# Sparse attention on one core: TensorE transposes the newer unit's weights before it forms the older unit's value products

## The chip, the core and the metric

The kernel runs on one core of one Trainium2 chip. The metric is the device time of one execution in microseconds (us), lower is better. The engines are named as the profile names them: PE is TensorE (matmuls and transposes), PEld its weight loads, DVE is VectorE, ACT is ScalarE, POOL is GpSimd and SP the queue that issues the transfers of weights.

## What is computed

The reference is two transformer blocks over 512 tokens of width 1024, in fp32. The part that matters here is the sparse attention in the second layer of the second block (`nsa_mixer`): each query head attends in three branches, over compressed keys, over selected blocks of keys and over a sliding window, and a gate weighs the three outputs. For a block of 128 queries:

```
sc = einsum('bkgqd,bkcd->bkgqc', qn, k_cmp) * scale
p_cmp = masked_softmax(sc, cmp_end <= t)
o_cmp = einsum('bkgqc,bkcd->bkgqd', p_cmp, v_cmp)
...
o_slc = einsum('bkgqn,bkqnd->bkgqd', p_s, vs)
...
o_win = einsum('bkgqn,bknd->bkgqd', p_w, vw)
o = gb[0][..., None] * o_cmp + gb[1][..., None] * o_slc + gb[2][..., None] * o_win
```

With 512 tokens the selection keeps every block and the window covers every earlier key, so that both are plain causal attention over `(b + 1) * 128` keys for query block `b`. The compressed branch has 31 keys.

## The kernel before

The program is written per engine, one instruction stream each, and the streams meet at semaphores. It passes through stages (projections, attention, feed-forward blocks); at the end of a stage every engine waits for the others. The stage of this change is `attend_sparse` (line 2323), between the query projection and the output projection of the second layer.

The work of the stage is cut into 32 units. A unit is one pair of heads (`tile`, 8 of them) and one block of 128 queries (`b`, 0 to 3); `sparse_units` (line 2314) lists them with large and small `b` taking turns: 0, 3, 1, 2, 2, 1, 3, 0 and then 3, 0, 2, 1, 1, 2, 0, 3, twice over. A unit with `b` has 2 + 4(b + 1) blocks of 128 weights, that is 6, 10, 14 or 18.

A unit goes through six stations:

- scores on PE (`scores`, line 2355): two heads times the two long branches (1 and 2), and two small ones of branch 0 with 31 keys;
- masking and row maximum on DVE (line 2405), which frees the scores' banks, and the negated maximum (line 2410, semaphore `maxed`);
- exponentials with row sums on ACT (line 2437, semaphore `exped`);
- on DVE the reciprocal of the sums times the gates (lines 2420 to 2424) and the weighing of the exponentials (line 2428, semaphore `weighed`);
- transposes of the weighed blocks on PE (line 2388), up to four of them into one of two banks (ring `tp`), and copies of these banks to SBUF on ACT (line 2448, which frees a bank; the last one of a unit tells the semaphore `copied`);
- value products on PE (line 2377, semaphore `pv_done`), accumulated per tile; the tile's last unit ends with a drain of PE (line 2381).

All engines run the same loop `for i in range(n + 2)` (line 2358), in which the stations are shifted against each other. In step `i` PE forms the scores of branches 1 and 2 of unit `i + 1`, then the value products of unit `i - 2`, then the transposes of unit `i - 1`, and last the scores of branch 0 of unit `i + 1`:

```
if i + 1 < n:
    scores(i + 1, (1, 2))
...
if i + 1 < n:
    scores(i + 1, (0,))
```

DVE in step `i` takes all six scores of unit `i` (branches 1, 2, and 0 last), negates the maxima, and then weighs unit `i - 1`. ACT in step `i` takes the exponentials of unit `i`, and then copies the transposed blocks of unit `i - 1`. There are four banks for scores: the scores of branches 1 and 2 of a unit need the banks that DVE frees with the last scores of the unit before. Each engine works through its stream in order.

Of the kernel before, what the change touches and what calls it, by code (L numbers as in the profile page):

```python
# [29 lines left out]
P = 128  # L30
# [277 lines left out]
def two_blocks(nc, a, until=None):  # L308
    with ExitStack() as ctx:
# [3 lines left out]
        def sem(name):  # L313
            return ctx.enter_context(nc.semaphore(name))
# [31 lines left out]
        def K(name, *shape):  # L346
            if name in CONST:
                (at, n), src = CONST[name], const
            else:
                where = TABLES[name not in TABLES[0][0]][0]  # L350
                (at, n), src = where[name], tables
            v = src[:, at:at + n]
            if len(shape) == 2:
                return v.rearrange("p (a b) -> p a b", a=shape[0])
            if len(shape) == 3:
                return v.rearrange("p (a b c) -> p a b c", a=shape[0], b=shape[1])
            return v
# [5 lines left out]
        def cut(t, at, *shape):  # L363
            n = int(np.prod(shape))
            v = t[:, at:at + n]
            if len(shape) == 2:
                return v.rearrange("p (a b) -> p a b", a=shape[0])
            if len(shape) == 3:
                return v.rearrange("p (a b c) -> p a b c", a=shape[0], b=shape[1])
            return v  # L370

        ident, ones1 = K("ident"), K("ones")[:, 0:1]
# [4 lines left out]
        tp = Ring(sem, "turned", 2)  # L377
# [12 lines left out]
        turn_bank = tp.bank  # L390
# [12 lines left out]
        weighed = sem("weighed")  # L403
# [1888 lines left out]
        n_p = [cut(work, 12288, 2304), cut(work, 14592, 2304), xn.rearrange("p a b -> p (a b)")[:, 0:2304]]  # L2292
# [21 lines left out]
        def sparse_units():  # L2314

            units = []
            for g in range(0, KT, 2):
                up = g % 4 == 0
                for b in range(NB):
                    units += [(g, b if up else NB - 1 - b), (g + 1, NB - 1 - b if up else b)]  # L2320
            return units

        def attend_sparse(e, finish):


            eng = e.eng
            units = sparse_units()
            n = len(units)
# [5 lines left out]
            def at_of(b, br, hh):  # L2334

                keys = (b + 1) * P
                return hh * P if br == 0 else 2 * P + (2 * hh + br - 1) * keys

            def keys_of(b, br):
                return (b + 1) * P if br else NCMP  # L2340

            def blocks(b):
                return 2 + 4 * (b + 1)

            def scores(i, which):
                tile, b = units[i]
                kv = tile // 4
                q = slice(b * P, (b + 1) * P)
                for br in which:
                    keys = keys_of(b, br)  # L2350
                    seats = [e.give(e.S, e.sc) for _ in heads]
                    for hh, s in zip(heads, seats):
                        rows = slice(64 * hh, 64 * hh + 64)
                        k = n_kcmp[rows, kv, 0:keys] if br == 0 else n_kslc[rows, 2 * (br - 1) + kv, 0:keys]
                        eng.matmul(e.S.bank[s][:, 0:keys], (q_rot if br else q_raw)[rows, tile, q], k,  # L2355
                                   start=True, stop=True).then_inc(e.S.full[s], 1)

            for i in range(n + 2):
                par = i % 2
                if e.name == "pe":  # L2360
                    if i == 0:
                        scores(0, (1, 2, 0))
                    if i + 1 < n:
                        scores(i + 1, (1, 2))
                    if i >= 2:
                        tile, b = units[i - 2]
                        kv = tile // 4
                        if i - 2 in opens:
                            outs[tile] = e.give(e.A, e.acc)
                        eng.wait_ge(copied, e.nth(copied))  # L2370
                        for x in range(1 + 2 * (b + 1)):
                            for hh in heads:
                                br, k = (0, 0) if x == 0 else (1 + (x - 1) // (b + 1), (x - 1) % (b + 1))
                                at = at_of(b, br, hh) + k * P
                                v = n_vcmp[:, 64 * kv:64 * kv + 64] if br == 0 else \
                                    n_v[:, k, 128 * (br - 1) + 64 * kv:128 * (br - 1) + 64 * kv + 64]
                                mm = eng.matmul(e.A.bank[outs[tile]][64 * hh:64 * hh + 64, b * P:(b + 1) * P], v,  # L2377
                                                n_pt[par][:, at:at + P], start=x == 0, stop=x == 2 * (b + 1))
                        mm.then_inc(pv_done, 1)
                        if i - 2 in closes:  # L2380
                            eng.drain().then_inc(e.A.full[outs[tile]], 1)
                    if 1 <= i <= n:
                        eng.wait_ge(weighed, e.nth(weighed))
                        total = blocks(units[i - 1][1])
                        for at in range(0, total, 4):
                            t = e.give(tp, e.tp)
                            for x in range(at, min(at + 4, total)):
                                mm = eng.transpose(turn_bank[t][:, (x - at) * P:(x - at + 1) * P],  # L2388
                                                   n_p[(i - 1) % 3][:, x * P:(x + 1) * P], ident)
                            mm.then_inc(tp.full[t], 1)  # L2390
                    if i + 1 < n:
                        scores(i + 1, (0,))
                elif e.name == "dve":
                    if i < n:
# [4 lines left out]
                        for br in (1, 2, 0):  # L2399
                            keys = keys_of(b, br)  # L2400
                            mask = K("causal")[:, (3 - b) * P:4 * P] if br else K("cmp", NB, 32)[:, b, 0:NCMP]
                            for hh in heads:
                                s = e.take(e.S, e.sc)
                                at = at_of(b, br, hh)
# [25 lines left out]
                elif e.name == "act":  # L2430
                    if i < n:
                        _, b = units[i]
                        eng.wait_ge(maxed, e.nth(maxed))
                        for hh in heads:
                            for br in range(3):
                                p = n_p[i % 3][:, at_of(b, br, hh):at_of(b, br, hh) + keys_of(b, br)]
                                x = eng.activation(p, p, ACT.Exp, bias=n_neg[par][:, 2 * br + hh:2 * br + hh + 1],
                                                   accum_out=n_den[par][:, 2 * br + hh:2 * br + hh + 1])
                        x.then_inc(exped, 1)
                    if 1 <= i <= n:  # L2440
# [3 lines left out]
                        total = blocks(units[i - 1][1])  # L2444
                        for at in range(0, total, 4):
                            t = e.take(tp, e.tp)
# [21 lines left out]
        def pe_run(e):  # L2468
# [174 lines left out]
            e.stage_end("sparse_q")  # L2643
            e.use(e.duo)
            attend_sparse(e, None)
            e.use(e.single)
            e.stage_end("sparse")
# [9 lines left out]
        def act_run(e):  # L2657
# [170 lines left out]
            act.activation(gates, gates, ACT.Exp, scale=-1.0).then_inc(rooted, 1)  # L2828
            e.use(e.duo)
            attend_sparse(e, lambda t, b: act.activation(y[:, t, :], b[:, :], ACT.Copy))  # L2830
            e.use(e.single)
            e.stage_end("sparse")
# [9 lines left out]
        def dve_run(e):  # L2842
# [221 lines left out]
            for p in n_p:  # L3064
                dve.memset(p[:, 0:2 * P], 0.0)
            e.use(e.duo)
            attend_sparse(e, None)
            e.use(e.single)
            e.stage_end("sparse")
# [150 lines left out]
```

## Time and profile before

| | |
|---|---|
| time, median of 3 runs | 3918.15 us (3917.72 to 3918.2) |
| the profiled execution's own time | 3920.8 us |
| span of its instructions in the trace | 3919.0 us |
| the stage's score products (line 2355), first start | 3304.9 us |
| the stage's last value products (line 2377) | 3491.77 us, for 2.19 us |
| mean granted clock of PE over the span | 0.956 of full speed |

The table is read so: the stage lasts some 190 us of the span of 3919 us, and it has 32 units. The granted clock is a share of 2.4 GHz; it is either 1.00, which is 2.4 GHz, or 0.50, which is 1.2 GHz, and a mean in between is a mixture of the two. Rows of PE count passes: an fp32 product of scores or values is two passes, a transpose is one. In the timeline a PE row's length goes from the start of its first pass to the modelled end of its last one.

### The profile page before, as it was taken

Reading aid. Unit: us, or ns where it says so; the run is one execution under the profiler, and the core shown is the slowest. Engines: PE = TensorE matmul, PEld = TensorE weight load, DVE = VectorE, ACT = ScalarE, POOL = GpSimd, SP = SyncE. Lnnn points to the kernel's source line nnn. Section 1 sums busy time; section 2 is a strip of 40 time slices with the busy share of each in tenths; the row PEclk is TensorE's granted clock in tenths of the full one; section 3 lists DMA queues with packets and bytes.
Section 4 is the critical chain, followed back from the end, with each engine's and each line's share of the span. In section 5 each row is a group of like instructions: output and inputs, shape, how many; then the busy total and the mean of one; then the engine's idle time right before and its main releaser. Section 6 shows DMA issues by size and latency. Waiting matters only on the chain.

```text
span 3919.0 us, 49470 instructions
## 1 busy us (share of the span) xinstructions
PE 3684.9 (94%) x19084; PEld 2912.6 (74%) x19084; DVE 1884.6 (48%) x3837; ACT 1390.8 (35%) x2471; POOL 107.3 (3%) x183
## 2 busy tenths in 40 slices
PE   8979999989998999999999989999899998889999
PEld 3458975778887888777777767887788877667887
DVE  4656735566566333555555453334333344764333
ACT  1142212432233222555555543223222232863222
POOL 1100000011111000000000000000000000000000
PEclk9979999989999999999999999999799997999999
DMA  6500015426662222111111112223222221002222
GB/s 251 193 1 1 1 60 193 156 97 220 231 215 104 91 102 84 72 65 49 49 50 65 58 70 86 95 91 105 88 81 95 88 73 44 2 23 86 86 107 76
DMA packets 47299, 362.87 MB, mean 93 GB/s; under 512 B 5232, under 2 KB 5616, under 8 KB 28144
## 3 DMA queue, kind: packets, MB, share of 16 engines
q1 hardware_dynamic: 23616, 272.47, 19.0%
q0 software_dynamic: 23472, 87.50, 6.4%
q8 instruction: 142, 2.33, 0.2%
q14 instruction: 69, 0.57, 0.0%
HBM read 357.86 MB, written 2.10 MB: 92 GB/s over the span
## 4 chain that ended last, share of the span: by engine, by line
PE 84%; DVE 7%; issue 4%; ACT 3%; PEld 1%; DVEq 1%; DMA 0%; PEldq 0%; ACTq 0%; POOL 0%; SPq 0%; POOLq 0%
PE bank L793 20%; PE bank L798 20%; PE bank L799 20%; PE bank L756 5%; PE bank L1591 5%; PE bank L1925 1%; PE bank L1913 1%; PE bank L1942 1%; PE bank L2388 1%; PE bank L774 1%; PE bank L2355 1%; PE bank L1901 1%; PE bank L735 1%; DVE w_lo_sb L1210 1%; PE bank L2377 1%
## 5 line engine op out<-in xcount | busy, mean ns | idle before, releaser
L793 PE MATMUL bank<-x_hi_sb,w_hi_sb 128*128 128x512 f32 x2704 | 1089.7, 403 | 68.1 <-DVE x_lo_sb L1337 20.0
L798 PE MATMUL bank<-x_lo_sb,w_hi_sb 128*128 128x512 f32 x2704 | 1066.4, 394 | 0.0
L799 PE MATMUL bank<-x_hi_sb,w_lo_sb 128*128 128x512 f32 x2704 | 1066.1, 394 | 0.0
L793 PEld LDWEIGHTS bank<-x_hi_sb,w_hi_sb 128*128 128x128 f32 x2704 | 516.0, 191 | 213.3 <-issue 83.9
L1033 ACT ACTIVATE w_hi_sb<-slab_sb 128x1024 fp32r<-128x1024 f32 (+2 forms) x525 | 477.2, 933 | 445.7 <-PE bank L793 258.7
L1210 DVE TENSOR_TENSOR w_lo_sb<-slab_sb,w_hi_sb 128x1024 fp32r<-128x1024 f32 (+2 forms) x525 | 544.6, 1070 | 172.3 <-ACT w_hi_sb L1033 155.2
L799 PEld LDWEIGHTS bank<-x_hi_sb,w_lo_sb 128*128 128x128 f32 x2704 | 515.7, 191 | 111.1
L798 PEld LDWEIGHTS bank<-x_lo_sb,w_hi_sb 128*128 128x128 f32 x2704 | 516.9, 191 | 101.0
L1361 DVE TENSOR_TENSOR hid_sb<-silu_gate_sb,bank 128x512 f32<-128x512 f32 x110 | 75.7, 688 | 625.1 <-PE bank L799 625.1
L793 PE MATMUL bank<-hid_hi_sb,w_hi_sb 128*128 128x512 f32 x880 | 343.3, 390 | 0.0
L799 PE MATMUL bank<-hid_hi_sb,w_lo_sb 128*128 128x512 f32 x880 | 342.9, 390 | 0.0
L798 PE MATMUL bank<-hid_lo_sb,w_hi_sb 128*128 128x512 f32 x880 | 342.9, 390 | 0.0
L1117 ACT ACTIVATE hid_hi_sb<-hid_sb 128x512 f32 (+1 forms) x110 | 69.5, 632 | 588.7 <-DVE hid_sb L1361 588.7
L799 PEld LDWEIGHTS bank<-hid_hi_sb,w_lo_sb 128*128 128x128 f32 x880 | 165.4, 188 | 34.5
L793 PEld LDWEIGHTS bank<-hid_hi_sb,w_hi_sb 128*128 128x128 f32 x880 | 165.5, 188 | 34.3
L798 PEld LDWEIGHTS bank<-hid_lo_sb,w_hi_sb 128*128 128x128 f32 x880 | 165.5, 188 | 34.1
L2976 DVE SCALAR_TENSOR_TENSOR h_sb<-bank,fold_sb,h_sb 128x512 f32<-128x512 f32 x64 | 48.1, 751 | 293.3 <-PE bank L799 293.3
L1114 ACT ACTIVATE silu_gate_sb<-bank 128x512 f32<-128x512 f32 x110 | 65.7, 597 | 269.9 <-PE bank L799 269.9
L1591 PE MATMUL bank<-sq_sb 128*128 128x128 f32 x1088 | 134.6, 288 | 6.3 <-DVE sq_sb L1784 6.3
L1591 PEld LDWEIGHTS bank<-sq_sb 128*128 128x128 f32 x1088 | 131.9, 203 | 9.4 <-DVE sq_sb L1784 7.4
L756 PE MATMUL bank<-xn_sb,slab_sb 128*128 128x512 f32 x288 | 124.8, 593 | 1.3 <-issue 1.3
L1444 DVE CUSTOM_DVE_ANT_0 keep_sb<-keep_sb,tables_sb 128x1024 f32<-128x1024 f32 x104 | 122.8, 1220 | 3.8 <-DMA keep_sb<-ada 2.5
(351 smaller groups left out, 3975.3 us busy)
## 6 DMA issues: line engine op xcount, KB each, us to landing
slab_sb<-weights SPq DMA_DIRECT2D x81, 2048.0 KB, 7.7
slab_sb<-weights SPq DMA_DIRECT2D x44, 1536.0 KB, 6.4
keep_sb<-ada POOLq DMA_DIRECT2D x104, 512.0 KB, 4.8
slab_sb<-weights SPq DMA_DIRECT2D x20, 1280.0 KB, 5.9
work_sb<-ada POOLq DMA_DIRECT2D x49, 512.0 KB, 5.5
tables_sb<-ada POOLq DMA_DIRECT2D x7, 512.0 KB, 6.7
h_sb<-x SPq DMA_DIRECT2D x4, 512.0 KB, 7.2
out<-h_sb SPq DMA_DIRECT2D x8, 256.0 KB, 2.0
```

The costliest lines, as they stand in the source:

```text
L756: mm = pe.matmul(bank[s][:, 0:width], slab[i][:, k * stride + t * P:k * stride + t * P + cols], x(k), start=k == 0, stop=k == nkt - 1)
L793: mm = pe.matmul(e.A.bank[s][:, :], w_hi[p][:, w], hi, start=first, stop=False)
L798: pe.matmul(e.A.bank[s][:, :], w_hi[p][:, w], lo, start=False, stop=False)
L799: return pe.matmul(e.A.bank[s][:, :], w_lo[p][:, w], hi, start=False, stop=last)
L1033: e.eng.activation(w_hi[p][:, 0:cols], e.raw[:, quarter * cols:(quarter + 1) * cols], ACT.Copy).then_inc(w_hi_ready, 1)
L1114: act.activation(sg[:, :], bank[s][:, :], ACT.Silu).then_inc(gate_ready, 1)
L1117: act.activation(hid_hi[:, at + pair, :], hid[:, pair, :], ACT.Copy).then_inc(hid_hi_ready, 1)
L1210: dve.tensor_tensor(w_lo[p][:, 0:cols], slab[e.raw_at][:, quarter * cols:(quarter + 1) * cols], w_hi[p][:, 0:cols].bitcast(F32), ALU.subtr ...
L1361: dve.tensor_tensor(hid[:, pair, :], sg[:, :], bank[s][:, :], ALU.mult).then_inc(product_ready, 1)
L1444: dve.tensor_tensor_reduce(out=buf, in0=buf, in1=c_row, scale=1.0, scalar=0.0, op0=ALU.mult, op1=ALU.add, accum_out=mod[:, n:n + 1]).then_ ...
L1591: mm = pe.matmul(b[:, x * P:(x + 1) * P], l(x), r(x), start=n == 0, stop=n == len(prods) - 1)
L2976: lambda half, k, b: dve.scalar_tensor_tensor(out=h[:, k, :], in0=b[:, :], scalar=fold[:, n, 2, k:k + 1], in1=h[:, k, :], op0=ALU.mult, op ...
```

## The change

In each step the transposes of unit `i - 1` and the value products of unit `i - 2` change places; nothing else is touched. Line numbers behind the moved pieces shift: the transposes stand in line 2371 of the new file, the value products in line 2386.

```diff
                     if i + 1 < n:
                         scores(i + 1, (1, 2))
+                    if 1 <= i <= n:
+                        eng.wait_ge(weighed, e.nth(weighed))
+                        total = blocks(units[i - 1][1])
+                        for at in range(0, total, 4):
+                            t = e.give(tp, e.tp)
+                            for x in range(at, min(at + 4, total)):
+                                mm = eng.transpose(turn_bank[t][:, (x - at) * P:(x - at + 1) * P],
+                                                   n_p[(i - 1) % 3][:, x * P:(x + 1) * P], ident)
+                            mm.then_inc(tp.full[t], 1)
                     if i >= 2:
                         tile, b = units[i - 2]
...
                         mm.then_inc(pv_done, 1)
                         if i - 2 in closes:
                             eng.drain().then_inc(e.A.full[outs[tile]], 1)
-                    if 1 <= i <= n:
-                        eng.wait_ge(weighed, e.nth(weighed))
-                        total = blocks(units[i - 1][1])
...
                     if i + 1 < n:
                         scores(i + 1, (0,))
```

How the instructions stand on PE in steps 10 and 11, before. L2355 are scores, L2377 value products, L2388 transposes; a row counts instructions, not passes.

```order
 L2355 MATMUL bank<-keep_sb,work_sb 128x256 x4
 L2377 MATMUL bank<-work_sb,keep_sb 64x128 x18
 L2388 MATMUL bank<-const_sb,work_sb 128x128 x6
 L2355 MATMUL bank<-keep_sb,work_sb 128x31 x2
 L2355 MATMUL bank<-keep_sb,work_sb 128x256 x4
 L2377 MATMUL bank<-sq_sb,keep_sb 64x128 x6
 L2388 MATMUL bank<-const_sb,work_sb 128x128 x14
 L2355 MATMUL bank<-keep_sb,work_sb 128x31 x2
```

And the same two steps on PE with the change (L2371 are the transposes, L2386 the value products):

```order
 L2355 MATMUL bank<-keep_sb,work_sb 128x256 x4
 L2371 MATMUL bank<-const_sb,work_sb 128x128 x6
 L2386 MATMUL bank<-work_sb,keep_sb 64x128 x18
 L2355 MATMUL bank<-keep_sb,work_sb 128x31 x2
 L2355 MATMUL bank<-keep_sb,work_sb 128x256 x4
 L2371 MATMUL bank<-const_sb,work_sb 128x128 x14
 L2386 MATMUL bank<-sq_sb,keep_sb 64x128 x6
 L2355 MATMUL bank<-keep_sb,work_sb 128x31 x2
```

The value products moved from in front of the transposes to behind them; in front of the two small score products (128x31) there now stand value products.

The end of the loop on PE before, steps 30 to 33:

```order
 L2377 MATMUL bank<-work_sb,keep_sb 64x128 x10
 L2388 MATMUL bank<-const_sb,xn_sb 128x128 x14
 L2355 MATMUL bank<-keep_sb,work_sb 128x31 x2
 L2377 MATMUL bank<-sq_sb,keep_sb 64x128 x14
 L2388 MATMUL bank<-const_sb,work_sb 128x128 x6
 L2377 MATMUL bank<-work_sb,keep_sb 64x128 x6
 L2388 MATMUL bank<-const_sb,work_sb 128x128 x18
 L2377 MATMUL bank<-sq_sb,keep_sb 64x128 x18
```

And with the change:

```order
 L2371 MATMUL bank<-const_sb,xn_sb 128x128 x14
 L2386 MATMUL bank<-work_sb,keep_sb 64x128 x10
 L2355 MATMUL bank<-keep_sb,work_sb 128x31 x2
 L2371 MATMUL bank<-const_sb,work_sb 128x128 x6
 L2386 MATMUL bank<-sq_sb,keep_sb 64x128 x14
 L2371 MATMUL bank<-const_sb,work_sb 128x128 x18
 L2386 MATMUL bank<-work_sb,keep_sb 64x128 x6
 L2386 MATMUL bank<-sq_sb,keep_sb 64x128 x18
```

In the last steps no scores follow, and the last two units' value products now stand one behind the other after the last 18 transposes. The streams of DVE, ACT, POOL and SP are the same in both.

## Rows read from the trace of the kernel before

**Rows 1.** Busy time by stretch: us PE, PEld, DVE, ACT, POOL; granted clock, DMA share, GB/s.
```profile
3360.00:3400.00 40.00, 34.82 (x344) 24.60 (x342) 31.09 (x167) 33.88 (x122) 0.00 (x0) 1.00 0.01 2
3304.00:3494.00 190.00, 163.12 (x1536) 115.00 (x1536) 135.06 (x711) 151.75 (x506) 0.00 (x0) 0.95 0.01 1
```

**Rows 2.** Waits within 3304 to 3494: who for whom, us in total, times, longest.
```profile
DVE work_sb L2405 <- PE bank L2355: 27.1, 23, 2.6
DVE xn_sb L2405 <- PE bank L2355: 12.8, 10, 2.1
...
ACT work_sb L2437 <- DVE small_sb L2410: 10.1, 17, 2.5
ACT sq_sb L2448 <- PE bank L2388: 10.1, 17, 3.1
```

**Rows 3.** Timeline of PE, steps 10 and 11: start, us, what, [idle before].
```profile
3365.84 1.60 PE L2355 MATMUL bank<-keep_sb,work_sb 64*128 64x31 f32 x12
3367.37 2.19 PE L2377 MATMUL bank<-work_sb,keep_sb 128*64 128x128 f32 x36
3369.48 0.87 PE L2388 MATMUL bank<-const_sb,work_sb 128*128 128x128 f32 x6
3370.29 1.60 PE L2355 MATMUL bank<-keep_sb,work_sb 64*128 64x31 f32 x12
3371.82 0.88 PE L2377 MATMUL bank<-sq_sb,keep_sb 128*64 128x128 f32 x12
3373.59 1.09 PE L2388 MATMUL bank<-const_sb,work_sb 128*128 128x128 f32 x8 [0.90 <-DVE work_sb L2428]
...
3375.85 1.81 PE L2355 MATMUL bank<-keep_sb,work_sb 64*128 64x31 f32 x12
```

**Rows 4.** Timeline of DVE in the same steps.
```profile
3366.28 0.19 DVE L2405 CUSTOM_DVE_ANT_0 work_sb<-bank,tables_sb 128x31 f32<-128x31 f32 x1 [1.71 <-PE bank L2355]
...
3367.38 1.16 DVE L2428 TENSOR_SCALAR work_sb<-work_sb,small_sb 128x31 f32<-128x31 f32 x6
...
3370.73 0.19 DVE L2405 CUSTOM_DVE_ANT_0 xn_sb<-bank,tables_sb 128x31 f32<-128x31 f32 x1 [0.81 <-PE bank L2355]
...
3371.84 1.70 DVE L2428 TENSOR_SCALAR work_sb<-work_sb,small_sb 128x31 f32<-128x31 f32 x6
```

**Rows 5.** Timeline of PE: value products of the two other sizes.
```profile
3332.29 1.31 PE L2377 MATMUL bank<-work_sb,keep_sb 128*64 128x128 f32 x20
...
3338.47 1.75 PE L2377 MATMUL bank<-sq_sb,keep_sb 128*64 128x128 f32 x28
```

**Rows 6.** Timeline of PE in step 8: value products that end with a drain.
```profile
3355.91 2.19 PE L2377 MATMUL bank<-work_sb,keep_sb 128*64 128x128 f32 x36
3358.37 0.84 PE L2388 MATMUL bank<-const_sb,work_sb 128*128 128x128 f32 x6 [0.27 <-issue]
```

**Rows 7.** Timeline of DVE and PE, steps 2 and 30: weighing and the transposes after it.
```profile
3319.11 1.96 DVE L2428 TENSOR_SCALAR work_sb<-work_sb,small_sb 128x31 f32<-128x31 f32 x6
3322.07 1.09 PE L2388 MATMUL bank<-const_sb,work_sb 128*128 128x128 f32 x8
...
3476.24 1.70 DVE L2428 TENSOR_SCALAR xn_sb<-xn_sb,small_sb 128x31 f32<-128x31 f32 x6
3478.07 1.10 PE L2388 MATMUL bank<-const_sb,xn_sb 128*128 128x128 f32 x8
```

**Rows 8.** Busy time by stretch, cut where the granted clock changes (columns as in Rows 1).
```profile
3304.91:3321.98 17.07, 14.03 (x62) 8.34 (x62) 13.46 (x67) 11.09 (x41) 0.00 (x0) 0.50 0.00 1
3321.98:3485.82 163.84, 141.88 (x1412) 101.09 (x1412) 119.10 (x641) 137.40 (x459) 0.00 (x0) 1.00 0.01 2
3485.82:3489.23 3.41, 3.03 (x20) 2.58 (x20) 1.73 (x6) 0.41 (x1) 0.00 (x0) 0.50 0.00 0
```

**Rows 9.** Timeline of PE in the last steps, around the fall of the clock.
```profile
3485.73 1.50 PE L2377 MATMUL bank<-work_sb,keep_sb 128*64 128x128 f32 x12 [1.74 <-ACT work_sb L2448]
3487.61 3.65 PE L2388 MATMUL bank<-const_sb,work_sb 128*128 128x128 f32 x18 [0.38 <-DVE work_sb L2428]
```

More of the change, by code:

```diff
@@ L2381, in attend_sparse @@
                             eng.drain().then_inc(e.A.full[outs[tile]], 1)
-                    if 1 <= i <= n:
-                        eng.wait_ge(weighed, e.nth(weighed))
-                        total = blocks(units[i - 1][1])
[L2385 to L2390, printed above, removed]
                     if i + 1 < n:
```

## The prediction

> **What bounds the stage now.** I first read busy time by stretch [rows 1]. No engine is full in the stage: in 40 us of its steady part PE is busy 34.8 us, ACT 33.9 and DVE 31.1, and DMA does nothing. So engines wait for each other, and the waits say for what [rows 2]. DVE stood 27.1 + 12.8 = 39.9 us in 33 waits for the small scores (L2355), the last thing PE issues in a step; the rest of DVE's wait is nothing of note. ACT waits for DVE's negated maxima and for PE's transposes. The loop that closes is therefore: small scores on PE, masking, maxima and weighing on DVE, transposes on PE, small scores of the next unit.
>
> The timeline of steps 10 and 11 shows one turn of it [rows 3, 4]. PE starts the small scores of unit 10 at 3365.84; DVE takes them at 3366.28 and weighs unit 9 from 3367.38 to 3368.54. Beside this PE forms the long scores and then 36 passes of value products, 3367.37 to 3369.56. The transposes start at 3369.48, not when the weights are ready but when the value products are through; the small scores of unit 11 follow at 3370.29, a turn of 4.45 us. The next turn takes the other course: the 12 passes of value products start at 3371.82 and are over at 3372.70, the weights are ready at 3371.84 + 1.70 = 3373.54, and PE is idle for 0.90 us until the transposes start at 3373.59. So **the value products lie under DVE's weighing**: free in the second kind of turn, and only their end sticks out in the first.
>
> **The change, part by part.** No instruction is added or removed, and only PE's order changes. DVE, ACT and the transfers have the same streams; POOL and SP have nothing to do with the loop.
>
> *Transposes forward.* They can start 0.05 us after the weights (3373.54 to 3373.59 [rows 3, 4]) in every turn. That gains what the value products stick out now. Turns whose small scores are followed by another unit's are steps 2 to 30, 29 of them; in 15 the transposes start late, from step 2 (weights at 3321.07, transposes at 3322.07) to step 30 (3477.94 and 3478.07) [rows 7], by 0.07 to 1.21 us. The lateness beyond 0.06 us sums to 9.6 us. This is the upper end of the gain: ACT's copies, which pace units of more than 8 blocks, do not begin before its exponentials are over.
>
> *Value products back.* They now stand between the transposes and the small scores, on the loop, with nothing of DVE's to hide them, since DVE already waits there in every turn. One block of them holds PE for its length less the 0.07 to 0.08 us by which the next piece starts before its modelled end (3369.56 against 3369.48): 0.88, 1.31, 1.75 and 2.19 us [rows 3, 5] give 0.81, 1.24, 1.68 and 2.12. Each size occurs 8 times: 46.8 us. Units 29, 30 and 31 (1.68 + 0.81 + 2.12 = 4.6) have no small scores behind them, which leaves 42.2. One of the 29, the 12 passes of step 2, runs at the lower clock and takes 1.50 instead of 0.88 (the same number of passes at that clock [rows 9]): 0.5 more.
>
> *The drain.* Where a tile closes, PE drains after its value products: 3355.91 + 2.19 = 3358.10, and the transposes start at 3358.37 instead of 3358.03 [rows 6], 0.34 us. Six such drains fall in the 29 steps: 2.0 us now on the loop. Bounds: nothing, if the drain finds the array empty by then, and 4 us.
>
> *The end.* Behind the last 18 transposes there stand now 12 passes of value products (0.81) and a drain (0.34), where PE waited for ACT's last two copies; 1 us of wait or less covers most of it. I take 0.5, between 0 and 1.2.
>
> Sum at the full clock: 42.2 + 0.5 + 2.0 - 9.6 + 0.5 = 35.6 us. For the two turns shown: transposes at 3368.60 instead of 3369.48, then 2.12 more, 4.45 becomes 5.69; and 0.81 more, 5.56 becomes 6.37.
>
> *The clock.* It held 1.00 for 163.84 us of the stage, with PE idle 0.90 us ahead of the transposes in such turns; it fell for 3.41 us after 6 transposes and an idle time of 1.74 us [rows 8, 9]. With the change PE is idle from the long scores to the weights: 3371.89 to 3373.59 in step 11 [rows 3], 1.70 us, and so in most steps. The row that it is nearest to is the one after which the clock fell. In a turn at 1.2 GHz the value products cost 0.62 us more per 12 passes (1.50 against 0.88), 1.26 on average (24 passes); the transposes and small scores, doubled in their 0.06 us a pass, some 0.6. That is 1.9 us a turn, and a fall of 3.41 us covers half a turn: about 1 us each. Bounds: no fall, 0; every turn, 29 x 1.9 = 55 us. The turns keep two bursts of PE work each, so I take five short falls, 5 us.
>
> The forecast is +36 + 5 = +41 us. The profiled execution took 3920.8 us (span 3919.0, with 1.8 around it) and so would take 3962; the median of the runs is 2.65 lower, 3918.15, and there the forecast is **3959 us**, slower by 1.0%.
>
> **The rivals.**
>
> *ACT is the bound, and the kernel gets faster.* ACT is busy 33.9 of 40 us, and it waits 10.1 us for the transposes of units that go to one of the two buffers alone [rows 1, 2]. If ACT's copies set the pace, earlier transposes would feed it sooner and the value products would run beside its work: the gain of 9.6 us and no price, 3918.15 - 9.6 = 3909 us. It decides when ACT finds its next maxima ready whenever it has copied. Against it: ACT waited 10.1 us, in 17 waits, for the maxima of units in `work` [rows 2], which come after the small scores. The Trainium skill (Perfetto Trace Analysis, Identifying the Most-Contended Engine) says to take the engine of the highest occupancy as the bottleneck and to improve that one first, with matmul busy time left aside for PE; by that page ACT would be it. The waits do not bear this out. Chance 0.04.
>
> *DVE's long maskings hide the value products: no change.* DVE masks the next unit's long scores meanwhile. If it were busy with them until the small scores come, delay there would cost nothing, and the time would be 3918 less or more a few us. It needs DVE to be later than PE by 1.2 us a turn; it is earlier by 39.9 / 33 = 1.2 us. Chance 0.03.
>
> *The clock falls for most of the stage.* Then the 55 us come on top of 36: 3918.15 + 91 = 4009 us; from two fifths of the turns on it is above 3976. For it speaks the 1.74 us row, against it that short idle times are in every turn before and the clock held for 163.84 us [rows 8]. The Trainium skill (TensorE: Matmul & The Clock Gate, A second HAM failure mode: psum-queue depth-cycling) tells of a kernel whose short idle times between groups of matmuls, while it cycled through PSUM banks, made the clock swing between its two levels. Before the change this stage does cycle through two banks with short waits, and the rows show no swing in 163.84 us; by the rule alone this rival would be the likeliest. Chance 0.10.
>
> *Smaller loss.* PE may start the small scores' weight loads under the last value products, or ACT may hide part; 15 to 28 us, 3933 to 3946. Chance 0.03.
>
> That PE's order does not change is excluded by the two lists of its instructions.
>
> **How the numbers follow.** The forecast has 0.80. Its own range goes from 35.6 without the drains and with 0.1 us less in each of the 29 turns (2.0 + 2.9 off, some 30, 3948) to two fifths of the turns at the lower clock (36 + 22, 3976). That leaves out the rivals, 0.20, and is the range. Measurements of this kernel tell 0.2%, 8 us, from no change: faster 0.04, same 0.03, slower 0.93.
>
> **What would show it.** In the profile after, DVE's waits for L2355 grow from 39.9 to about 75 us; every turn has its value products between transposes and small scores; PE is idle 1 to 2 us before the transposes, always until L2428; the stage ends near 3530 instead of 3494. The granted clock over the stage shows whether 5 us for falls is right. The prediction is wrong if DVE does not wait longer, if the small scores start before the value products end, or if ACT is found busy from copy to exponential without a gap.

## The result and the profile after

The changed kernel takes 3966.73 us (median of 4 runs, 3962.29 to 3968.17); the kernel before took 3917.93 us beside it (4 runs). The ratio is 1.0123, 95% interval [1.0111, 1.0135]: slower by 1.2%, 48.8 us. Run once more it took 3965.93 us, ratio 1.0121 [1.0105, 1.0137]. The forecast was 3959 us, slower by 1.0%, in a range of 3948 to 3976. The profiled execution took 3962.29 us (span 3960.5), the fastest of the four, so that its trace shows some 4 us less than the median.

Busy time of the changed kernel by stretch (columns as in Rows 1): 40 us of the steady part, and the whole stage:

```profile
3360.00:3400.00 40.00, 29.08 (x268) 21.45 (x266) 22.47 (x132) 27.51 (x93) 0.00 (x0) 0.92 0.00 1
...
3301.72:3536.35 234.63, 174.47 (x1536) 124.22 (x1536) 134.30 (x709) 151.89 (x506) 0.00 (x0) 0.91 0.00 1
```

The stage lasts 234.6 us where it lasted 189 (3304.9 to 3494.0). DVE and ACT do the same work in it (134 and 152 us, as in [rows 1]) and are now idle for more of it: ACT is busy 27.5 of 40 us instead of 33.9. The rest of the program is not longer: the stage begins 3.2 us earlier in this execution than in the one before, and the span grew by 41.5 us.

The waits of the changed kernel within the stage (who for whom, us, times, longest; L2371 are the transposes, L2386 the value products):

```profile
DVE work_sb L2405 <- PE bank L2355: 56.3, 23, 4.5
PEld bank L2371 <- DVE work_sb L2428: 43.9, 22, 3.0
ACT work_sb L2437 <- DVE small_sb L2410: 37.6, 22, 3.0
PE bank L2371 <- DVE work_sb L2428: 32.8, 22, 2.6
DVE xn_sb L2405 <- PE bank L2355: 28.4, 10, 4.4
```

DVE's wait for the small scores went from 39.9 us [rows 2] to 56.3 + 28.4 = 84.7 us, again in 33 waits; the forecast was about 75. PE's wait for the weights is now in all of 32 transposes (22 rows of one buffer here, 10 of the other). ACT's wait for the maxima of units in `work` went from 10.1 to 37.6 us: ACT is further from being the bound than before.

Timeline of PE in steps 10 and 11 of the changed kernel, to be held against [rows 3]:

```profile
3374.93 1.57 PE L2355 MATMUL bank<-keep_sb,work_sb 64*128 64x31 f32 x12 [0.27 <-issue]
3377.67 0.88 PE L2371 MATMUL bank<-const_sb,work_sb 128*128 128x128 f32 x6 [1.17 <-DVE work_sb L2428]
3378.48 2.19 PE L2386 MATMUL bank<-work_sb,keep_sb 128*64 128x128 f32 x36
3380.59 1.60 PE L2355 MATMUL bank<-keep_sb,work_sb 64*128 64x31 f32 x12
3383.89 1.10 PE L2371 MATMUL bank<-const_sb,work_sb 128*128 128x128 f32 x8 [1.70 <-DVE work_sb L2428]
3385.30 0.93 PE L2371 MATMUL bank<-const_sb,work_sb 128*128 128x128 f32 x6 [0.31 <-ACT work_sb L2448]
3386.16 0.88 PE L2386 MATMUL bank<-sq_sb,keep_sb 128*64 128x128 f32 x12
3386.97 1.81 PE L2355 MATMUL bank<-keep_sb,work_sb 64*128 64x31 f32 x12
```

Timeline of DVE in the same steps, to be held against [rows 4]:

```profile
3375.34 0.19 DVE L2405 CUSTOM_DVE_ANT_0 work_sb<-bank,tables_sb 128x31 f32<-128x31 f32 x1 [2.83 <-PE bank L2355]
...
3376.45 1.17 DVE L2428 TENSOR_SCALAR work_sb<-work_sb,small_sb 128x31 f32<-128x31 f32 x6
...
3381.04 0.19 DVE L2405 CUSTOM_DVE_ANT_0 xn_sb<-bank,tables_sb 128x31 f32<-128x31 f32 x1 [2.05 <-PE bank L2355]
...
3382.14 1.70 DVE L2428 TENSOR_SCALAR work_sb<-work_sb,small_sb 128x31 f32<-128x31 f32 x6
```

In the first turn the weights are ready at 3377.62, the transposes start 0.05 us later, the 36 passes follow at 3378.48, and only then, at 3380.59, the small scores for which DVE has waited 2.05 us when it gets them at 3381.04. The turn took 4.45 us and takes 3380.59 - 3374.93 = 5.66; the next one went from 5.56 to 6.38. PE is idle 1.17 and 1.70 us before the transposes.

Busy time of the changed kernel in stretches cut where the granted clock changes (columns as before):

```profile
3318.28:3355.83 37.55, 27.41 (x263) 19.19 (x261) 22.80 (x117) 24.84 (x81) 0.00 (x0) 1.00 0.01 2
3355.83:3359.24 3.41, 3.41 (x26) 2.93 (x26) 0.47 (x2) 1.47 (x3) 0.00 (x0) 0.50 0.00 0
...
3362.66:3366.07 3.41, 3.41 (x31) 3.08 (x30) 0.36 (x4) 2.14 (x6) 0.00 (x0) 0.50 0.00 0
```

Timeline of PE in step 8, in the last of these stretches:

```profile
3362.24 1.19 PE L2371 MATMUL bank<-const_sb,work_sb 128*128 128x128 f32 x6 [1.38 <-DVE work_sb L2428]
3363.35 3.49 PE L2386 MATMUL bank<-work_sb,keep_sb 128*64 128x128 f32 x36
```

The clock fell to 1.2 GHz nine times between 3355 and 3530, each time for 3.41 us; before it held for 163.84 us [rows 8]. The 36 passes at 3363.35 took 3.49 us instead of 2.19, and they are on the loop now: DVE's wait for the small scores behind them is the longest of the waits above, 4.5 us.

### The profile page after: what moved, and what is told of

Read it like the earlier page. It is cut to its first block, busy times and chain, and to the rows that moved or that the text cites. A ratio compares the mean times of both kernels' runs of the same rounds, so it can differ in the third digit from the quotient of the medians.

```text
span 3960.5 us, 49470 instructions
## 1 busy us (share of the span) xinstructions
PE 3689.6 (93%) x19084; PEld 2919.7 (74%) x19084; DVE 1884.6 (48%) x3837; ACT 1391.0 (35%) x2471; POOL 107.3 (3%) x183
## 4 chain that ended last, share of the span: by engine, by line
PE 82%; DVE 8%; issue 4%; ACT 3%; PEld 1%; DVEq 1%; DMA 0%; PEldq 0%; ACTq 0%; POOL 0%; SPq 0%; POOLq 0%
PE bank L793 20%; PE bank L799 19%; PE bank L798 19%; PE bank L756 5%; PE bank L1591 5%; PE bank L2386 1%; PE bank L2371 1%; PE bank L1925 1%; PE bank L1942 1%; PE bank L1913 1%; PE bank L774 1%; PE bank L735 1%; PE bank L1901 1%; DVE w_lo_sb L1210 1%; PE bank L1888 1%
```

## The experiments

The theory was that the loss is the value products' time between the transposes and the small scores, on the loop that DVE's waits close, plus falls of the clock. Its rivals: that ACT paces the loop, that the order of transposes and value products matters by itself, that value products cost the same wherever they stand, and that the falls are harmless.

**Value products behind the small scores.** Of the change only their place against the small scores is undone.

```diff
                             mm.then_inc(tp.full[t], 1)
+                    if i + 1 < n:
+                        scores(i + 1, (0,))
                     if i >= 2:
                         tile, b = units[i - 2]
...
                             eng.drain().then_inc(e.A.full[outs[tile]], 1)
-                    if i + 1 < n:
-                        scores(i + 1, (0,))
```

> The order of a step is long scores, transposes, small scores, value products: of the change only the place of the value products against the small scores is undone. Theory (the loss is the value products' time between transposes and small scores): the loop is rid of all 42 us of them, of the six drains and, with PE waiting less, of the falls of the clock; what is left is how late the transposes start where 36 passes and the long scores outlast the weighing, some 4 to 5 us instead of the 9.6 us of the kernel before: 3910 to 3918 us, about as fast as before. Rival (transposes first are what costs, since the value products come a step's part later and the copies with them): it stays near the changed kernel, 3950 to 3967 us.

Measured: 3916.3 us (11 runs), ratio 0.9996 [0.9987, 1.0005]. All of the loss is gone although the transposes still go first. DVE's waits in the stage of this run are back where they were [rows 2]:

```profile
DVE work_sb L2405 <- PE bank L2355: 23.0, 22, 2.2
...
DVE xn_sb L2405 <- PE bank L2355: 12.4, 10, 2.2
```

Busy time of its steady part, in which the clock holds:

```profile
3322.41:3480.00 157.59, 138.94 (x1378) 101.23 (x1378) 117.78 (x628) 132.03 (x445) 0.00 (x0) 1.00 0.01 2
```

So transposes first is not what costs; value products ahead of the small scores is. (Here the value products and the long scores still lie between small scores and transposes, as before.)

**Few value products, in either order.** Each unit's products are cut to the compressed branch, 4 passes; the values of the two long branches are left out.

```diff
-                        for x in range(1 + 2 * (b + 1)):
+                        for x in range(1):
...
-                                                n_pt[par][:, at:at + P], start=x == 0, stop=x == 2 * (b + 1))
+                                                n_pt[par][:, at:at + P], start=True, stop=True)
```

In the changed order:

> The changed order with 4 passes of value products per unit (the compressed branch alone; the two long branches' values are left out) instead of 12 to 36. Theory: 29 blocks of value products cost 0.36 us each instead of 0.81 to 2.12 us, 10.5 instead of 42.7 us, and 2 us at the end: 34 us less than the changed kernel, 3933 us; more falls of the clock, since PE has less to do, may take back up to 10 of it. Rival (ACT's copies pace the loop): the value products run beside them and nothing changes, 3962 to 3968 us.

In the order before:

> The order of the kernel before with 4 passes of value products per unit (the long branches' values left out). Theory: the value products lie under the weighing, so only what sticks out is saved, 9.6 us, and 2 us at the end: 3906 us, against 34 us for the same cut in the changed order. Rival (value products cost the same wherever they stand, since PE is the bound): the cut saves as much as in the changed order, about 34 us, 3884 us.

Measured: 3933.53 us in the changed order, 33 us less than the changed kernel, so that ACT does not pace the loop; 3914.26 us in the order before, ratio 0.9992 [0.9982, 1.0001], which cannot be told from no gain, so that the place of the products decides what they cost. The 33 us are a net figure: the clock was lower in this stage than in the changed kernel's, as its busy time shows.

```profile
3301.00:3508.00 207.00, 159.79 (x896) 97.42 (x894) 134.01 (x709) 152.39 (x507) 0.00 (x0) 0.76 0.00 1
```

A mean of 0.76 over 207 us is 99 us at 1.2 GHz, against 43.9 and 57.3 us in two executions of the changed kernel (below). What the cut would save at one and the same clock was not run, so that meeting the 34 us expected does not confirm their sum. In the order before, 12 us had been expected. The trace of that run suggests what took them back: the clock, which held there before, fell five times in the steady part, as in the middle row here. The runs with filler below test it.

```profile
3317.89:3341.78 23.89, 17.23 (x128) 10.92 (x126) 17.88 (x94) 20.39 (x65) 0.00 (x0) 1.00 0.01 1
3341.78:3348.61 6.83, 6.53 (x24) 3.35 (x25) 5.05 (x21) 3.36 (x15) 0.00 (x0) 0.50 0.01 4
3348.61:3427.12 78.51, 56.70 (x423) 35.78 (x422) 60.72 (x331) 69.75 (x234) 0.00 (x0) 1.00 0.00 1
```

**Filler for the clock.** Transposes of the identity are put ahead of the wait for the weights, into the bank that the first real transposes overwrite. First 16 of them, in the changed order:

```diff
-                        eng.wait_ge(weighed, e.nth(weighed))
                         total = blocks(units[i - 1][1])
                         for at in range(0, total, 4):
                             t = e.give(tp, e.tp)
+                            if at == 0:
+                                for x in range(16):
+                                    eng.transpose(turn_bank[t][:, (x % 4) * P:(x % 4 + 1) * P], ident, ident)
+                                eng.wait_ge(weighed, e.nth(weighed))
```

> The changed order with 16 transposes of the identity put ahead of each wait for the weights, into the bank that the first real transposes overwrite: 0.9 us of PE work in an idle time of 1.1 to 1.7 us. Theory (beside the 36 us on the loop, about 10 us go to ten falls of the granted clock): the clock holds 1.00 from the second unit on and the time falls by 7 to 11 us, to 3956 to 3960 us. Rival (the falls are harmless, since PE waits in them anyway, and the surplus over 36 us lies elsewhere): 3964 to 3968 us, or more where the filler is in the way.

Measured: 3957.21 us, ratio 1.0106 [1.009, 1.0121]: 9.5 us less than without. That lies in the range expected, but as a net figure, as the next runs show. Then the same filler with few value products in the order before:

> The order of the kernel before with 4 passes of value products per unit (long branches' values left out) and 16 transposes of the identity ahead of each wait for the weights. The cut alone gave 3.5 us where 12 were expected, and the trace showed six falls of the clock more. Theory (the cut saves what sticks out, and the emptier PE gives most of it back to the clock): with the clock held up by the filler the 12 us appear, 3903 to 3908 us. Rival (what sticks out was never on the loop): 3913 to 3917 us as without the filler.

Measured: 3925.12 us, ratio 1.0019 [1.001, 1.0029]: slower than without the filler, against both expectations. The timeline of PE in one step of this run shows why (L2388 is the filler):

```profile
3365.31 0.44 PE L2377 MATMUL bank<-work_sb,keep_sb 128*64 128x128 f32 x4
3365.68 1.97 PE L2388 MATMUL bank<-const_sb 128*128 128x128 f32 x16
3367.48 0.82 PE L2391 MATMUL bank<-const_sb,work_sb 128*128 128x128 f32 x6
```

Timeline of DVE, the weighing that these transposes wait for:

```profile
3365.33 1.16 DVE L2431 TENSOR_SCALAR work_sb<-work_sb,small_sb 128x31 f32<-128x31 f32 x6
```

The weights are ready at 3366.49, but 16 transposes hold PE from 3365.68 to 3367.48, 1.8 us: 0.11 us each, not the 0.06 of a value pass that had been reckoned with. The filler did what the 36 passes do in the kernel before, it outlasted the weighing. So both were run again with 8.

> The changed order with 8 instead of 16 transposes of the identity ahead of each wait for the weights. The run with 16 showed that one costs 0.11 us, not 0.06: 1.8 us a step, longer than some idle times, so that its gain of 9.5 us was net of what it held up. Eight take 0.9 us and fit. Theory (35.6 us on the loop at the full clock, the rest falls of the clock): 3950 to 3957 us, if eight are enough to hold the clock. Rival (the clock is worth little): 3962 to 3968 us.

> The order of the kernel before with 4 passes of value products per unit (long branches' values left out) and 8 transposes of the identity ahead of each wait. With 16 the time was 3925 us: 1.8 us of filler outlast the weighing, as the 36 passes do. Theory (what sticks out, 9.6 us, and 2 us at the end are saved, and the clock held up): 3903 to 3909 us. Rival (what sticks out is worth only the 3.5 us that the cut alone gave): 3912 to 3917 us.

Measured: 3950.95 us in the changed order, ratio 1.0086 [1.007, 1.0103], 15.8 us less than the changed kernel; and 3907.74 us for few value products in the order before, ratio 0.9977 [0.9967, 0.9987], 9.4 us less than before. Both lie where the theory put them; adding work to PE made both faster. Busy time in the changed order with 8 fillers, steady part of the stage, with the clock at 1.00 throughout:

```profile
3322.00:3520.00 198.00, 171.13 (x1634) 125.40 (x1630) 119.06 (x633) 135.66 (x456) 0.00 (x0) 1.00 0.01 1
```

Timeline of PE in step 10 of this run (L2371 is the filler, L2374 the transposes, L2389 the value products):

```profile
3370.85 1.57 PE L2355 MATMUL bank<-keep_sb,work_sb 64*128 64x31 f32 x12 [0.27 <-issue]
3372.35 1.09 PE L2371 MATMUL bank<-const_sb 128*128 128x128 f32 x8
3373.59 0.87 PE L2374 MATMUL bank<-const_sb,work_sb 128*128 128x128 f32 x6
3374.39 2.19 PE L2389 MATMUL bank<-work_sb,keep_sb 128*64 128x128 f32 x36
3376.51 1.60 PE L2355 MATMUL bank<-keep_sb,work_sb 64*128 64x31 f32 x12
```

The turn is 3376.51 - 3370.85 = 5.66 us, exactly as in the changed kernel. So it is with the others: of the 29 turns (from the start of the small scores to the start of the next, steps 2 to 30, read from the timelines), 18 in the changed kernel's first profiled execution take what they take here, within 0.02 us. The other eleven, those and no others with a stretch at 1.2 GHz in them, are longer by 10.2 us together. The filler changes no turn that ran at 2.4 GHz anyway; what it saves is the falls. The rival that falls are harmless is out.

DVE's waits for the small scores with 8 fillers:

```profile
DVE work_sb L2408 <- PE bank L2355: 49.8, 22, 3.8
...
DVE xn_sb L2408 <- PE bank L2355: 23.7, 9, 3.8
```

**The changed kernel again.**

> The changed kernel once more, for its spread and its falls of the clock: 3962 to 3968 us, eight to twelve stretches of 3.4 us at the lower clock in the stage. If the falls are what is left over the 36 us, executions with more time at the lower clock take longer.

Measured: 3965.93 us (4 runs, 3965.76 to 3966.44), as expected. The clock fell twelve times after the start of the stage, eleven times for 3.41 us and once for 6.83. The profiled execution took 3966.44 us, 4.15 us more than the one that was profiled first, and the clock was lower in it. Busy time of this execution over the steady part:

```profile
3318.00:3530.00 212.00, 159.10 (x1386) 114.36 (x1387) 117.55 (x632) 136.23 (x456) 0.00 (x0) 0.90 0.00 1
```

And of the one that was profiled first:

```profile
3318.28:3529.91 211.63, 156.03 (x1426) 112.31 (x1425) 121.33 (x647) 137.53 (x459) 0.00 (x0) 0.94 0.01 1
```

Added up over the whole stage from the changes of the granted clock in the traces, the clock was at 1.2 GHz for 43.9 us in the faster execution, for 57.3 us in the slower one, and for 6.4 us with 8 fillers; the stages lasted 235.3, 239.6 and 223.6 us (with the last copy of outputs). That is 4.3 / 13.4 = 0.32 and 11.7 / 37.5 = 0.31 us lost for each us at the lower clock, 1.1 us for a fall of 3.41 us, on average over the whole stage. Turn by turn the slower execution tells the same as the faster one: 14 of its 29 turns take what they take with 8 fillers, and the 15 with a stretch at 1.2 GHz in them are longer by 15.3 us together.

**Small scores behind the second group of transposes.** If whatever stands between the weights and the small scores is on the loop, then so are the groups of transposes that wait for ACT's copies. The small scores were moved ahead of them, in the changed order and in the order before:

```diff
                             mm.then_inc(tp.full[t], 1)
+                            if at + 4 >= min(8, total) and at < 8 and i + 1 < n:
+                                scores(i + 1, (0,))
...
-                    if i + 1 < n:
-                        scores(i + 1, (0,))
+                    if i == 0:
+                        scores(1, (0,))
```

> The changed order, but the small scores of the next unit stand behind the second group of transposes (which ends the part that never waits for ACT), and the rest of the transposes and the value products come behind them. Theory (whatever stands between weighing and small scores is on the loop): value products and the groups that wait for ACT's copies both leave the loop; DVE then waits little, and ACT, busy about 4.8 us a step, is next: some 0.3 to 0.8 us a step less than before, 3895 to 3910 us, faster than both kernels. Rival (the small scores' banks come free only after DVE has masked half of the long scores, so the early place makes PE wait there and holds the other transposes back): no gain over the kernel before, 3915 to 3930 us.

> The order of the kernel before (value products ahead of the transposes) with the small scores behind the second group of transposes. Theory: the groups that wait for ACT leave the loop, but the value products still delay the transposes by what they stick out (9.6 us in all): between the kernel before and the run with transposes first, 3900 to 3914 us. Rival as there: 3915 to 3930 us.

Measured: 3905.84 us with the changed order, ratio 0.9973 [0.9961, 0.9984]; 3909.89 us with the order before, ratio 0.9982 [0.9973, 0.9991]. Both are faster than both kernels by more than a measurement is uncertain, and both lie where the theory put them. Timeline of PE in the version with the transposes first, around the small scores of one step:

```profile
3388.84 1.09 PE L2371 MATMUL bank<-const_sb,work_sb 128*128 128x128 f32 x8 [0.35 <-DVE work_sb L2430]
3390.15 0.41 PE L2355 MATMUL bank<-keep_sb,work_sb 64*128 64x31 f32 x4 [0.21 <-DVE small_sb L2407]
3390.49 1.09 PE L2371 MATMUL bank<-const_sb,work_sb 128*128 128x128 f32 x8
```

DVE's waits for the small scores in the stage of this version:

```profile
DVE work_sb L2407 <- PE bank L2355: 14.2, 22, 1.4
...
DVE xn_sb L2407 <- PE bank L2355: 8.1, 11, 1.6
```

Its busy time in 40 us of the steady part:

```profile
3360.00:3400.00 40.00, 37.12 (x377) 27.14 (x374) 33.12 (x177) 36.21 (x128) 0.00 (x0) 1.00 0.01 2
```

DVE waits 22.3 us instead of 39.9 [rows 2]; the small scores did wait for a bank, as the rival said, but 0.21 us in this step. ACT is now busy 36.2 of 40 us.

**ACT's copy of the output later.** In that version ACT's copy of a closed tile waits for PE's drain with the next exponentials behind it; it was put behind the exponentials of the next step.

```diff
                         x.then_inc(exped, 1)
+                    if i >= 3 and i - 3 in closes:
+                        s = e.take(e.A, e.acc)
+                        finish(units[i - 3][0], e.A.bank[s]).then_inc(e.A.free[s], 1)
...
-                    if i >= 2 and i - 2 in closes:
-                        s = e.take(e.A, e.acc)
-                        finish(units[i - 2][0], e.A.bank[s]).then_inc(e.A.free[s], 1)
             if e.name == "act":
+                s = e.take(e.A, e.acc)
+                finish(units[n - 1][0], e.A.bank[s]).then_inc(e.A.free[s], 1)
```

> The run with the small scores behind the second group of transposes, and on ACT the copy of a closed tile's output (which there waits 4.5 us in 7 waits for PE's drain, with the next exponentials queued behind it) put behind the exponentials of the next step. Theory (ACT, 36 of 40 us busy, is now near the bound, and its idle time counts): about 3 to 5 us less than that run, 3900 to 3904 us. Rival (DVE's wait for the small scores still ends each turn): no change, 3904 to 3908 us.

Measured: 3906.47 us, ratio 0.9973 [0.9963, 0.9983]: no change. ACT's wait for the drain fell to 2.0 us, but DVE's waits for the small scores stayed at 14.5 and 8.1 us, as the rival said. What bounds this version was not followed further.

## Why the prediction was right, and where it was off

*The loop.* Shown. The value products under DVE's weighing were free but for what stuck out [rows 3, 4], and behind the transposes they are on the way to the small scores. Moving the small scores alone ahead of them takes away all 49 us, and a cut of the value products is worth 33 us in one order (net of a lower clock) and 3.5 us (9.4 with the clock held) in the other. Those 9.4 us are what stuck out with the end of the stage, 7.8 us in the 29 turns and 1.5 behind them by the traces (9.6 and 2 expected).

*The sum at the full clock.* Forecast 35.6 us. The kernel with 8 fillers takes 33.9 us more than the kernel before, 3950.95 against 3917.1, and its stage in the trace is longer by as much. Turn by turn, from both traces: the time from the first transposes to the small scores grew by 44.8 us in the 29 turns (forecast 42.2 + 0.5 + 2.0 = 44.7), the transposes start 9.8 us less late (9.6), and DVE's part of the turns is 0.4 us shorter, which makes 34.6. The last steps take 13.6 us in both, where 0.5 more had been forecast. The start of the stage takes 0.7 us less, since the kernel before stayed at 1.2 GHz until 3321.98 [rows 8] and this one until 3307.94; turn 2 gains 0.4 us by the same. Without these two gains the loss is some 35 us, worked out and not run. So the sum was right in its terms and not only in its total. The two turns that were worked out came to 5.66 and 6.38 us where 5.69 and 6.37 were forecast.

*The clock.* This is the term that was mis-sized. "I take five short falls, 5 us": the price of a fall was nearly right (about 1 us forecast, 1.1 to 1.2 measured), their number was not. The first execution had nine between 3355 and 3530, the second twelve after the start of the stage. The turns with such stretches are longer than the same turns with 8 fillers by 10.2 us in the first execution and by 15.3 us in the second. With the 34.6 us above, and 0.8 us more and 0.1 us less in the last steps, these are the 45.6 and 49.9 us by which the two stages are longer than the stage before; the medians of the two measurements are 48.8 and 48.0 us longer. The idle time of 1.74 us that the prediction compared with [rows 9] pointed the right way; the choice of five falls had no row behind it and was too low. Two details were wrong as well: a transpose was counted at 0.06 us a pass and takes 0.11, and 24 passes at 0.62 us per 12 are 1.24, not 1.26 us.

*DVE's waits* were to grow to about 75 us and grew to 84.7. With 8 fillers, where the clock holds, they are 49.8 + 23.7 = 73.5 us; so the difference is falls, which DVE waits out too. The stage was to end near 3530 and ended at 3536, in an execution in which it had begun 3.2 us earlier.

*The rivals.* ACT as the bound: ACT's waits for maxima grew and its busy time fell from 33.9 to 27.5 of 40 us. The Trainium skill (Perfetto Trace Analysis, Identifying the Most-Contended Engine) has the engine of the highest occupancy optimized first. The traces here do not bear that out: ACT was that engine (PE's matmul time left aside), yet putting the transposes that feed it first made the kernel slower by 1.2%, and without the delay of the small scores it was worth nothing (3916.3 us). Where no engine was full, the waits decided and not the share. DVE's maskings did not hide anything: its waits grew.

The clock did not fall for most of the stage, but it fell nine and twelve times in the two executions where it had held, at a cost of about a quarter of the loss in one and a third in the other. The Trainium skill (TensorE: Matmul & The Clock Gate, A second HAM failure mode: psum-queue depth-cycling) tells of such swings with short idle times between groups of matmuls. This trace agrees in kind, though PE's idle time here is a wait for DVE's weights (1.17 and 1.70 us in steps 10 and 11) and not for a bank.

## What to carry to other kernels

In a loop in which engines wait for each other, find the one instruction whose wait closes it (here the small scores that DVE waits for in every turn), and move only that one forward: what is put between its last input and it costs its full time, and what stands behind it is free as far as it fits under the other engine's work (here all but some 10 us of the value products did). The same two small products placed after the second group of transposes made the kernel 0.27% faster, where the change, which hurried the larger pieces, made it 1.2% slower. And price the engine's clock with its idle time: here taking work from PE brought falls of its clock that gave back most of a gain (3.5 us instead of 9.4), and moving work out of PE's wait brought falls that added to the loss.

## What the runs showed that was not expected

Work that does nothing made the kernel faster. Eight transposes of the identity in each idle time of PE, 256 in all, took 15.8 us off the changed kernel and 6.5 us off the one with few value products, by the clock alone; sixteen were too many (9.5 us off the one, 10.9 us on top of the other). And two profiled executions of the same program differ by 4.15 us, with 43.9 us of the stage at 1.2 GHz in one and 57.3 in the other. What sets how often the clock falls in an execution was not followed.
